# Eight of 32 pieces of a key-turning stream are issued inside the attention instead of the projections

### Which function is being tuned?

```python
z = h @ p["w_in"]
q, k, v, a, gate = jnp.split(z, [...])
...
else:
    kc = jnp.concatenate([win_k, k], axis=1)      # win_k: cached keys, (8, 2048, 8, 64)
    vc = jnp.concatenate([win_v, v], axis=1)
    for _, dil in DIL_CONFIGS:                    # ((128, 1), (512, 4), (2048, 16))
        o_i, l_i = dilated_branch_sample(q, kc, vc, dil)
attn = combine_branches(outs, lses).reshape(B, T, ATTN_WIDTH)
u = a * jax.nn.sigmoid(gate)
c = causal_dwconv(u_ctx, p["conv_w"]) + p["conv_b"]
c = jax.nn.silu(layer_norm(c, p["ln_conv_g"], p["ln_conv_b"]))
mix = jnp.concatenate([rms_norm(attn, p["g_out_attn"]), rms_norm(c, p["g_out_conv"])], axis=-1)
x = x + rms_norm(mix @ p["w_out"], p["g_post_mix"])
```

### What was edited?

24 pieces instead of 28 are handled ahead of the attention's tables, and no doubled calls are left among the projections. The last eight pieces use buffers in the first three weight slots, GpSimd joins them, and two calls of the stream follow each of windows 3 to 7. The first three weights of the next stage move behind window 7. The buffers of windows 1 and 2 change places, so that window 1 can be loaded before the last projection has ended. Three small tiles of the convolution's roots move.

```diff
-    PLACES = (47104, 119808, 160064)
+    PLACES = (47104, 160064, 119808)
...
-    WORDS += [place("WORDS2", RING, [P, KEYS]), place("WORDS3", RING + 5504, [P, KEYS])]
+    HALVES += [place(f"HALVES{2 + i}", RING + 3584 * i, [P, 2, KEYS], U16) for i in range(2)]
+    PLANES += [place(f"PLANES{2 + i}", RING + 3584 * (2 + i), [P, 2, KEYS], U16) for i in range(2)]
+    WORDS += [place(f"WORDS{2 + i}", RING + 3584 * (4 + i), [P, KEYS]) for i in range(2)]
...
-    LATE = PIECES - 4
-    PIECES_AT = {u: 1 for u in (*range(NT, 3 * NT, 2), 9, 13, 15, 19, 23, *range(3 * NT, XFIRST))}
-    PIECES_AT.update({24: 2, 28: 2, 32: 2, XFIRST: 2, XFIRST + 1: 2})
+    LATE = PIECES - 8
+    PIECES_AT = {u: 1 for u in (*range(NT, 3 * NT, 2), 11, 15, 19, 23, *range(3 * NT, XFIRST), XFIRST)}
...
-        def key_stream(p):
+        def key_stream(p, first, end):
-            if p < PIECES:
+            if first <= p < end:
                 turn_keys(p)
-            if 0 <= p - 1 < PIECES:
+            if first <= p - 1 < end:
                 part_keys(p - 1)
-            if 0 <= p - 2 < PIECES:
+            if first <= p - 2 < end:
                 keep_keys(p - 2)
...
-        while p < LATE + 2:
-            key_stream(p)
-            p += 1
+        for p in range(p, LATE + 2):
+            key_stream(p, 0, LATE)
         for i in range(2):
             sp.wait_ge(*at(f"kept{i}", LATE - 2 + i))
         load(wt[:, :], A["prompt_bias"], "tables", "p")
         load(ws[:, :], A["sample_bias"], "tables", "s")
-        key_stream(LATE + 2)
+        window(1)
         sp.wait_ge(*at("unit", LAST_IN))
         window(0)
-        for p in range(LATE + 3, PIECES + 2):
-            key_stream(p)
         sp.wait_ge(*at("csq_used", 2 * CH - 1))
         sp.wait_ge(*at("cn", (CONV_ORDER[CH - 1], CT - 1)))
-        window(1)
-        sp.wait_ge(*at("joined", (PIECES - 1, 1)))
         window(2)
-        for u in range(XFIRST, XFIRST + SLOTS - 1):
-            ...
-            weight(u)
...
             window(n)
+            if n < 8:
+                for p in range(LATE + 2 * (n - 3), LATE + 2 * (n - 2)):
+                    key_stream(p, LATE, PIECES)
+            if n == 7:
+                for u in range(XFIRST, XFIRST + SLOTS - 1):
+                    for i in range(2):
+                        sp.wait_ge(*at(f"kept{i}", PIECES - 2 + i))
+                    weight(u)
...
     @block.gpsimd
+        def join_keys(p):
+            pool.wait_ge(*at(f"planes{p % 2}", (p, 1, 1)))
+            if p >= 2:
+                pool.wait_ge(*at(f"kept{p % 2}", p - 2))
+            words = WORDS[place_of(p)][:, :].bitcast(U16).rearrange("p (n h) -> p h n", h=2)
+            for h in range(2):
+                pool.tensor_copy(words[:, h, :], PLANES[place_of(p)][:, h, :]).then_inc(*mark(joined_by(p), (p, h)))
+        for p in range(LATE, PIECES):
+            join_keys(p)
...
     @block.scalar
-        for p in range(joined, PIECES):
-            join_keys(p)
+        assert joined == LATE
```

More of the change, by code:

```diff
@@ L102 @@
           "ass": "xss", "csd": "std", "crs": "rstd", "mkv": "zt", "cmean": "csq_used", "csum": "cc", "qroot": "root", "qstat": "stat", "qrcp": "rcp", "att8": "att",
-          "mexp": "sexp", "mpn": "spn", "mpt": "spt", "mptr": "sptr", "mpv": "spv", "msc": "ssc", "cv0": "aev", "w_lo_a": "w_lo", "qzw": "qz", "cached2": "mem_in0", "turned0": "mem_in0", "turned1": "mem_in1", "planes0": "x_in0", "planes1": "x_in1", "gathered0": "x_in2", "kept0": "ident", "joined": "msd"}
+          "mexp": "sexp", "mpn": "spn", "mpt": "spt", "mptr": "sptr", "mpv": "spv", "msc": "ssc", "cv0": "aev", "w_lo_a": "w_lo", "qzw": "qz", "cached2": "x_in2", "turned0": "mem_in0", "turned1": "mem_in1", "planes0": "x_in0", "planes1": "x_in1", "gathered0": "x_in2", "kept0": "ident", "joined": "msd", "joined_late": "const"}
 class Signals:
@@ L242, in layout @@
     Yb = [mn(f"Y{i}", o, [P, NT, CW]) for i, o in enumerate((50176, 129024, 140288))]
-    STD = [place(f"STD{i}", RING + 8192 * i + 4096, [P, CW]) for i in range(CH)]
+    STD = [place("STD0", RING + 21504, [P, CW]), place("STD1", RING + 22912, [P, CW]), mn("STD2", 37376, [P, CW])]
     SQ = [mn(f"SQ{i}", 129024 + 1408 * i, [P, CW]) for i in range(4)]
@@ L371, in layout, with place_of, joined_by @@
     PIECES = AT * BD
-    LATE = PIECES - 4
-    PIECES_AT = {u: 1 for u in (*range(NT, 3 * NT, 2), 9, 13, 15, 19, 23, *range(3 * NT, XFIRST))}
-    PIECES_AT.update({24: 2, 28: 2, 32: 2, XFIRST: 2, XFIRST + 1: 2})
+    LATE = PIECES - 8
+    PIECES_AT = {u: 1 for u in (*range(NT, 3 * NT, 2), 11, 15, 19, 23, *range(3 * NT, XFIRST), XFIRST)}
     def pieces_until(u):
         return sum(n for v, n in PIECES_AT.items() if v < u)
-    def words_of(p):
-        return WORDS[p % 2 + (2 if p >= LATE else 0)]
+    def place_of(p):
+        return p % 2 + (2 if p >= LATE else 0)
+    def joined_by(p):
+        return "joined_late" if p >= LATE else "joined"
     def batch_slot(r):
@@ L514, in turn_keys @@
                 sp.wait_ge(*at(f"gathered{b % 2}", b))
-            t, name = HALVES[p % 2], f"turned{p % 2}"
+            t, name = HALVES[place_of(p)], f"turned{p % 2}"
             cols = slice(2 * P * k, 2 * P * (k + 1))
@@ L524, in part_keys @@
             if p >= 2:
-                sp.wait_ge(*at("joined", (p - 2, 1)))
+                sp.wait_ge(*at(joined_by(p - 2), (p - 2, 1)))
             for e in range(2):
                 for h in range(2):
-                    sp.dma_start(PLANES[p % 2][DH * e:DH * e + DH, h, :], HALVES[p % 2][h:P:2, e, :]).then_inc(*mark(f"planes{p % 2}", (p, e, h), 16))
+                    sp.dma_start(PLANES[place_of(p)][DH * e:DH * e + DH, h, :], HALVES[place_of(p)][h:P:2, e, :]).then_inc(*mark(f"planes{p % 2}", (p, e, h), 16))
         def keep_keys(p):
             b, k = divmod(p, AT)
-            sp.wait_ge(*at("joined", (p, 1)))
-            sp.dma_start(A["keys_turned"][b, :, k, :], words_of(p)[:, :]).then_inc(*mark(f"kept{p % 2}", p, 16))
-        def key_stream(p):
-            if p < PIECES:
+            sp.wait_ge(*at(joined_by(p), (p, 1)))
+            sp.dma_start(A["keys_turned"][b, :, k, :], WORDS[place_of(p)][:, :]).then_inc(*mark(f"kept{p % 2}", p, 16))
+        def key_stream(p, first, end):
+            if first <= p < end:
                 turn_keys(p)
-            if 0 <= p - 1 < PIECES:
+            if first <= p - 1 < end:
                 part_keys(p - 1)
-            if 0 <= p - 2 < PIECES:
+            if first <= p - 2 < end:
                 keep_keys(p - 2)
@@ L577, in _ @@
         load(ws[:, :], A["sample_bias"], "tables", "s")
-        key_stream(LATE + 2)
+        window(1)
         sp.wait_ge(*at("unit", LAST_IN))
         window(0)
-        for p in range(LATE + 3, PIECES + 2):
-            key_stream(p)
         sp.wait_ge(*at("csq_used", 2 * CH - 1))
         sp.wait_ge(*at("cn", (CONV_ORDER[CH - 1], CT - 1)))
-        window(1)
-        sp.wait_ge(*at("joined", (PIECES - 1, 1)))
         window(2)
-        for u in range(XFIRST, XFIRST + SLOTS - 1):
-            for i in range(2):
-                sp.wait_ge(*at(f"kept{i}", PIECES - 2 + i))
-            weight(u)
         sp.wait_ge(*at("ztok", ("v", AT - 1, 2)))
@@ L820, in join_keys @@
                 act.wait_ge(*at(f"kept{p % 2}", p - 2))
-            if p in (LATE, LATE + 1):
-                act.wait_ge(*at("unit", LAST_IN - 3 + p % 2))
-            words = words_of(p)[:, :].bitcast(U16).rearrange("p (n h) -> p h n", h=2)
+            words = WORDS[place_of(p)][:, :].bitcast(U16).rearrange("p (n h) -> p h n", h=2)
             for h in range(2):
-                act.activation(words[:, h, :], PLANES[p % 2][:, h, :], ACT.Copy).then_inc(*mark("joined", (p, h)))
+                act.activation(words[:, h, :], PLANES[place_of(p)][:, h, :], ACT.Copy).then_inc(*mark(joined_by(p), (p, h)))
         def join_to(n, joined):
```

### What does the profiler show before the change?

How to read it: one execution, slowest core, us unless ns; L and a number is a source line. 1 busy time by engine, 2 the same in 40 slices (tenths; PEclk the granted TensorE clock), 3 DMA queues, 4 the chain that set the end, 5 groups by cost and what they waited for, 6 DMA issues and landing times.

```text
span 1789.8 us, 29564 instructions
## 1 busy us (share of the span) xinstructions
PE 1689.1 (94%) x11614; PEld 1576.5 (88%) x11614; DVE 1110.3 (62%) x2050; ACT 927.0 (52%) x1680; POOL 2.2 (0%) x12
## 2 busy tenths in 40 slices
PE   7999889946999999999999889999999999999998
PEld 6999888924567999988778889999999999999998
DVE  5489896835775687444567567654576533676533
ACT  7444435653566776555456555444545533545533
POOL 0000000000000000000000000000000000000000
PEclk9999999968999999999999899999999999999999
DMA  9998979669432545543443334444444544444443
GB/s 314 242 247 198 231 178 211 130 202 332 170 114 87 170 147 166 163 131 120 144 131 115 94 114 134 141 130 141 132 141 150 151 132 143 130 141 145 146 135 105
DMA packets 417824, 284.02 MB, mean 159 GB/s; under 512 B 69675, under 2 KB 392353, under 8 KB 415887
## 3 DMA queue, kind: packets, MB, share of 16 engines
q1 hardware_dynamic: 412840, 273.31, 54.1%
q10 hardware_dynamic: 4847, 8.83, 1.5%
HBM read 226.97 MB, written 32.48 MB: 145 GB/s over the span
## 4 chain that ended last, share of the span: by engine, by line
PE 76%; DVE 6%; SPq 6%; ACT 5%; DMA 4%; issue 3%; DVEq 0%; ACTq 0%
PE bank L1341 71%; PE bank L1338 4%; DMA PLANES<-HALVES 2%; SPq L473 2%; SPq L528 1%; ACT whi L702 1%; SPq L518 1%; SPq L519 1%; DMA raw<-in_w_in_dram 1%; ACT WORDS L825 1%; DVE C L1931 1%; DVE cv L1931 1%; DVE wlo L1944 1%; DMA raw<-in_w_mk_dram 0%; DMA cached_t<-keys_turned 0%
## 5 line engine op out<-in xcount | busy, mean ns | idle before, releaser
L1944 DVE TENSOR_TENSOR wlo<-raw,whi 128x1024 fp32r<-128x1024 f32 (+1 forms) x312 | 374.3, 1201 | 274.3 <-ACT whi L702 274.0
L1341 PE MATMUL bank<-op_hi,whi 128*128 128x352 f32 x1632 | 539.3, 330 | 4.7 <-DVE wlo L1944 2.4
L1341 PE MATMUL bank<-op_hi,wlo 128*128 128x352 f32 x1632 | 525.8, 322 | 0.0
L1341 PE MATMUL bank<-op_lo,whi 128*128 128x352 f32 x1632 | 524.6, 321 | 0.0
L702 ACT ACTIVATE whi<-raw 128x1024 fp32r<-128x1024 f32 (+1 forms) x312 | 325.1, 1043 | 330.0 <-DMA raw<-in_w_up_dram 92.3
L1341 PEld LDWEIGHTS bank<-op_hi,whi 128*128 128x128 f32 x1632 | 307.4, 188 | 14.3 <-issue 10.5
L1341 PEld LDWEIGHTS bank<-op_lo,whi 128*128 128x128 f32 x1632 | 308.4, 189 | 0.6
L1341 PEld LDWEIGHTS bank<-op_hi,wlo 128*128 128x128 f32 x1632 | 307.4, 188 | 0.0
L1341 PE MATMUL bank<-fhi,whi 128*128 128x352 f32 x528 | 171.1, 324 | 0.0
L1341 PE MATMUL bank<-fhi,wlo 128*128 128x352 f32 x528 | 170.8, 323 | 0.0
L1341 PE MATMUL bank<-h1hi,whi 128*128 128x352 f32 x480 | 160.8, 335 | 3.3 <-DVE wlo L1944 3.3
(11 more groups left out here) (284 smaller groups left out, 2229.7 us busy)
## 6 DMA issues: line engine op xcount, KB each, us to landing
raw<-in_w_up_dram SPq DMA_DIRECT2D x132, 512.0 KB, 3.8
raw<-in_w_down_dram SPq DMA_DIRECT2D x48, 512.0 KB, 4.1
PLANES<-HALVES SPq DMA_DIRECT2D x128, 112.0 KB, 3.7
keys_turned<-WORDS SPq DMA_DIRECT2D x32, 448.0 KB, 3.2
cached_t<-keys_turned SPq DMA_DIRECT2D x8, 1792.0 KB, 8.9
raw<-in_w_out_dram SPq DMA_DIRECT2D x24, 512.0 KB, 4.2
raw<-in_w_xq_dram SPq DMA_DIRECT2D x24, 512.0 KB, 4.1
raw<-in_w_xo_dram SPq DMA_DIRECT2D x24, 512.0 KB, 4.2
```

The costliest lines, as they stand in the source:

```text
L1341: return pe.matmul(out, lhsT, rhs, start=first, stop=last, skip_group_check=shared)
L1944: dve.tensor_tensor(wlo[v % SLOTS][:, 0:nk, :], raw[v % SLOTS][:, 0:nk, :], whi[v % SLOTS][:, 0:nk, :].bitcast(F32), ALU.subtract).then_in ...
```

### How fast was the old version?

| what | before |
|---|---|
| median of three runs | 1789.27 us |
| the profiled execution's own time | 1791.59 us |
| its span | 1789.8 us |
| TensorE (matmul) busy | 1689.1 us, 94% |
| VectorE busy | 1110.3 us, 62% |
| ScalarE busy | 927.0 us, 52% |
| GpSimd busy | 2.2 us |
| mean granted TensorE clock | 0.98 |
| joins of the key stream on ScalarE | 64 x 1212 ns, 73.0 us |

### Did it help?

Run time stayed within half a per cent, up by 0.25%.

The changed kernel took 1795.02 us (median of 20 runs, 1792.27 to 1799.89), the kernel before 1789.79 us in the runs beside it. The ratio is 1.0025 with a 95% interval of [1.0015, 1.0036]: slower by about 5 us. The profiled execution of the changed kernel has a span of 1792.1 us, 2.3 us above that of before.

A forecast was written before the change was run, and what follows sets the result against it. TensorE was taken to bound the kernel, except where the projections hand over to the attention. From 1789 us, 5 off for the first group's earlier end and 3 added for the next group's late first window gave 1787 us, range 1772 to 1804.

The forecast's parts named there:

- the gap of 20.9 us: Between projections and attention: TensorE's 20.9 us wait behind the convolution's squares, queued behind ScalarE's joins of late pieces, vanishes.
- most of it can't be kept: At the attention's first group: it ends at 442 us, 5 us earlier than 447, so most of the gain is lost.
- the sum from the projections' end to the last value window's product: From 352 us: 17 to window 3, 9, 55.5, landing 6 and product 2, making 442 us.
- the projections' end: End of the projections: near 352 instead of 360 us, with 8 of roughly 14 us back from the 200 to 250 us stretch.
- the first pair: In SyncE's queue after window 2 and the outputs: the first two calls of the key stream take 9 us.
- the landing: After the three further pairs with a window each: 6 us for landing, ahead of a product of 2 us.
- The price of 8.2 us for a call by itself: In SyncE's key stream: one call per piece repeats every 8.2 us.
- the second group's first window: After window 7: the last piece and three weights go ahead of this window, making it 3 us late.
- The way to slower named ahead: Late pieces: each waits behind window data in the DMA queues or for GpSimd's joins, taking 10 us; time 1802 us.
- GpSimd's joins as the brake: Late pieces: waiting for GpSimd's joins makes each take 10 us instead of 8.2, giving 1802 us.

### Why was the prediction right and wrong?

The forecast was 1787 us, no change within 0.5% as the likeliest case. The time lies in the range and in that class, at 1795.02 us, but it moved the other way: 5 us slower, ratio 1.0025 [1.0015, 1.0036], where 2 to 3 us faster was forecast.

**The main cause.** SyncE issues in program order, and the change puts the eight late pieces of the key stream between the windows of cached keys and values that TensorE needs in the attention's first group. With these pieces left out, TensorE got from the end of the projections through the last product with such a window in 52 us (340.6 to 392.1). With them in, SyncE issued the last window only 92 us behind the end of the projections, at 433.2 us. So TensorE waited 45.8 us for the group's four value windows, windows 4 to 7, its clock fell to 0.55, and everything that the change had gained was given back before the second group. With the late pieces left out, the kernel took 1740.12 us; with them 1795.02.

**Right: the gap of 20.9 us vanishes.** The prediction said that the wait behind the convolution's squares, held by ScalarE's joins of late pieces, would go. It went: the longest wait for those squares from 60 to 345 us is 0.7 us.

**Right in kind: most of it can't be kept.** The prediction put the first group's end 5 us ahead of before. It came 0.4 us ahead by the start of the key-value product that follows the last window (446.49 against 446.94 us).

**Wrong, and the step that failed: the sum from the projections' end to the last value window's product.** The prediction took 17 us to window 3, 9 for the first pair of calls, 55.5 for three more with a window each, 6 to land and 2 for the product, together 90. It measured 105.4 us, from 341.1 to 446.5: 18.4 to window 3, 14.2 for the first pair, 59.6 for the three others, 9.6 from the last window's issue until the product started and 3.7 for the product at half the clock. The largest miss, 5 us, is the first pair: its four transposing DMAs, right behind the outputs and window 3, took 11.0 us to issue, where the stretch among the projections from which the price came has 1.2 to 1.3 us for each. Of the 3.6 us missed at the landing, 2.9 are the last window's own four issues, which the sum left out. The price of 8.2 us for a call by itself held better: between the value windows two calls took 16.5 to 17.9 us, and with all pieces behind window 9 the calls repeated every 8.1 us once no window was on its way.

**Mis-sized the other way: the projections' end.** It was put at 352 us, 8 us early, by looking at the stretch of 200 to 250 us alone. It came at 341.1 us. In that stretch TensorE's busy time rose from 41.8 to 45.8 us and its clock from 0.87 to 0.93. But from 100 to 200 us its busy time rose from 92.2 to 99.3 us as well, a stretch that the sum left out, and 4.5 us of that lie between 180 and 200 us, where a doubled call of the stream had stood ahead of a weight in SyncE's queue. With one early call put back the projections ended at 344.5 us and kept these 4.5 us. It is luck that this error of 11 us hid most of the 16 us of the step above.

**Right in kind, too small: the second group's first window.** It was priced at 3 us, since the last piece and three weights go ahead of it. It cost 4.2 us: 2.75 us of wait, and 1.5 us because 16 products took 3.17 instead of 1.71 us after it. With that window issued first, the kernel took 1789.73 us, ratio 0.9998 [0.9985, 1.0011]: the net loss was that one window's place.

**The way to slower named ahead** had a call take 10 instead of 8.2 us, behind window data in the DMA queues, and gave 1802 us. That wait did occur: the first call behind each of windows 4 to 6 took 4.2 to 5.6 us to issue its two transposing DMAs, the second 2.5 to 3.1 us. But the four pairs with their windows overran the sum by 9.3 us in all, 1.2 us a call and not 1.8, and the earlier end of the projections covered it. Its other form, GpSimd's joins as the brake, didn't occur: 2.3 us of join per piece, with over 5 us idle ahead of each.

**Order or load.** With windows 3 to 9 issued by ScalarE, the waits for value windows fell from 45.8 to 0.4 us, so the order of issue made them. But the pieces then took 111 us instead of 89, and TensorE waited 33.0 us for a later window of keys. With all pieces behind window 9 it waited 40.6 us at the same place. These kernels took 1782.11 and 1782.49 us. The order is worth 12 to 13 us of the 55; the rest is the pieces' own duration, which no order tried here hid. With the pieces alone SyncE spent 5.6 of a call's 8.1 us issuing, and the DMA engines were busy 0.7 of the time; which of the two bounds the duration was not settled.

### What carries over to other kernels?

Moving background work out of a full stage helps only if the next stage has that much slack ahead of its own deadline: add up the moved calls on the queue that issues them and compare it with the work that the bounding engine has up to the first load behind them. Price a call from a stretch with the traffic that it will meet, count the issues of the awaited load itself, and put a load with a deadline ahead of one without in the same in-order queue. When a gain vanishes, find the first point where both traces are level again, and look for the cause ahead of it. Where doubled calls go out, look at every stretch that had them, and not only at the worst.

### What did the runs show of the hardware?

Issuing windows from ScalarE instead of SyncE brought no more throughput from 350 to 500 us (246 GB/s against 244 in the changed kernel), but it moved the delay onto SyncE: a pair of transposing DMAs took 13.8 us to issue beside ScalarE's windows (358.14 to 372.03) against 5.6 us in the changed kernel (359.95 to 365.58). GpSimd's copies of 896 uint16 values with a stride on the output took 1.2 us each (1181 ns median in the changed kernel), as fast as ScalarE's 1214 ns.

TensorE's granted clock was 0.55 between 400 and 450 us, with waits of 13.1 to 15.9 us between short products. The product with a window took 3.2 us there instead of 1.74, which is the lower of its two levels, 1.2 GHz, against 2.4.
